# An attention and mixture-of-experts layer: expert results in two tensors, routing by ranks

## The diff under test

The results go to two tensors: the first 28 tiles in order of work to `yearly`, the other 19 to `ylate`. While tiles 30 to 45 run, GpSimd gathers for one block of 128 tokens per tile the rows that lie in `yearly` (others are out of bounds and skipped) into two buffers, and VectorE adds them with the gate `gke`, which is zero for a late result. The last loop gathers from `ylate` alone and adds with `gkl`. The two buffers take the place of constants (`misc`), which are cleared by a memset first. In the routing, masks come from a rank computed by pairwise comparison, the gates are computed behind the index chain, the product for the token table moves to GpSimd, four comparisons become one, and ScalarE's scaling for the table goes ahead of an exponential.

```diff
+EARLY = 28
...
-    y_d = nc.dram_tensor("yrows", [(NTILE - 1) * 128, D], F32, kind="Internal").ap()
+    ye_d = nc.dram_tensor("yearly", [EARLY * 128, D], F32, kind="Internal").ap()
+    yl_d = nc.dram_tensor("ylate", [(NTILE - 1 - EARLY) * 128, D], F32, kind="Internal").ap()
...
+    early = [misc[:, 1024 * i:1024 * (i + 1)] for i in range(2)]
...
# GpSimd
         load_gu(0)
         load_dn(0)
         load_gu(1)
-        po.wait_ge(route_v, route_v.all())
+        po.wait_ge(route_v, route_v.no("A"))
+        e.tensor_tensor(out=V1[:, :, NTILE:2 * NTILE], in0=A1, in1=rcst[:, R_TOK:R_TOK + 32].unsqueeze(2).broadcast_to([128, 32, NTILE]),
+                        op=ALU.mult).then_inc(values_done.at(), 1)
+        po.wait_ge(route_v, route_v.no("idxt"))
...
                 po.wait_ge(down_mm, down_mm.no(i - 1, 1))
                 load_dn(i - 1 + NSLOT)
+            t = i - EARLY - 2
+            if 0 <= t < NT:
+                for k in range(NY):
+                    last = max(n for n in range(EARLY) if n % NY == k)
+                    po.wait_ge(sent[k], sent[k].no(last))
+                po.wait_ge(route_v, route_v.all())
+                if t == 0:
+
+                    e.memset(misc[:], 0.0).then_inc(early_clear.at(), 1)
+                    po.wait_ge(early_clear, early_clear.all())
+                for k in range(2):
+                    if t >= 1:
+                        po.wait_ge(early_added, early_added.no(t - 1, k))
+                    e.indirect_dma_start(out=early[k], out_offset=None, in_=ye_d,
+                                         in_offset=bass.IndirectOffsetOnAxis(ap=idxe[:, 16 * k + t:16 * k + t + 1], axis=0),
+                                         bounds_check=last_early, oob_is_err=False).then_inc(got_early[k].at(t, by=16), 16)
...
-                e.indirect_dma_start(out=tail[2 * (t % 4) + k], out_offset=None, in_=y_d,
...
+                e.indirect_dma_start(out=tail[2 * (t % 4) + k], out_offset=None, in_=yl_d,
...
# VectorE, routing
-        def first_of_max(mask, values, top, what):
...
+        def ranks(rank, values, what):
+
+            d = prod[:, 0:256].rearrange("p (t e f) -> p t e f", e=4, f=4)
+            e.tensor_tensor(out=d, in0=values.unsqueeze(2).broadcast_to([128, NT, 4, 4]), in1=values.unsqueeze(3).broadcast_to([128, NT, 4, 4]),
+                            op=ALU.subtract).then_inc(route_v.at(what, "less"), 1)
+            dv.wait_ge(route_v, route_v.no(what, "less"))
+            d3 = prod[:, 0:256].rearrange("p (t n) -> p t n", n=16)
+            e.tensor_tensor(out=d3, in0=d3, in1=rcst[:, R_TIE:R_TIE + 16].unsqueeze(1).broadcast_to([128, NT, 16]), op=ALU.is_ge).then_inc(route_v.at(what, "ge"), 1)
+            dv.wait_ge(route_v, route_v.no(what, "ge"))
+            e.tensor_reduce(out=rank, in_=d, axis=AX.X, op=ALU.add).then_inc(route_v.at(what), 1)
...
+        ranks(rankg, rl[:, :, 0:4], "rankg")
+        after("rankg")
...
+        e.tensor_scalar(out=mg, in0=rankg, scalar1=0.0, scalar2=None, op0=ALU.is_equal).then_inc(route_v.at("mg"), 1)
...
+        ranks(ranke, sel, "ranke")
...
+        chosen(maskb[:, 0:256].rearrange("p (t e) -> p t e", e=16), 2.0, ALU.is_lt, "mask")
...
+        chosen(M12[:, 0], 0.0, ALU.is_equal, "M1")
+        after("M1")
+        chosen(M12[:, 1], 1.0, ALU.is_equal, "M2")
...
-        e.tensor_tensor(out=V1[:, :, NTILE:2 * NTILE], in0=A1, in1=rcst[:, R_TOK:R_TOK + 32].unsqueeze(2).broadcast_to([128, 32, NTILE]),
-                        op=ALU.mult).then_inc(route_v.at("values"), 1)
...
         e.tensor_tensor(out=idxt[:], in0=where, in1=empty, op=ALU.add).then_inc(route_v.at("idxt"), 1)
...
+        e.tensor_tensor(out=gke[:], in0=gk[:], in1=quo, op=ALU.mult).then_inc(route_v.at("gke"), 1)
+        after("gke")
+        e.tensor_tensor(out=gkl[:], in0=gk[:], in1=gke[:], op=ALU.subtract).then_inc(route_v.at("gkl"), 1)
...
# VectorE, at the end of tile iteration i
                 e.tensor_copy(out=yb[(i - 1) % NY][:, 512:1024], in_=ps[5][:]).then_inc(y_upper.at(i - 1), 1)
+            t = i - EARLY - 3
+            if 0 <= t < NT:
+                for k in range(2):
+                    dv.wait_ge(got_early[k], got_early[k].no(t))
+                    if k == 1:
+                        dv.wait_ge(early_added, early_added.no(t, 0))
+                    add_rows(t, k, early[k], gke).then_inc(early_added.at(t, k), 1)
```

More of the change, by code:

```diff
@@ L80 @@
 NTILE = NSLOT * PER
-R_IOTA, R_STRI, R_TOK, R_PRI, R_THR, R_LT, R_P = 0, 128, 256, 288, 292, 308, 564
-R_W = 566
+R_IOTA, R_TOK, R_THR, R_LT, R_P, R_TIE, R_SLOT = 0, 128, 160, 176, 432, 434, 450
+R_W = 454
+EARLY = 28
 def _make_consts():
@@ L100, in _make_route_consts @@
     c[:, R_IOTA:R_IOTA + 128] = np.arange(128)
-    c[:, R_STRI:R_STRI + 128] = p < np.arange(128)
     c[:, R_TOK:R_TOK + 32] = np.arange(32) % 16
-    c[:, R_PRI:R_PRI + 4] = 4 - np.arange(4)
+    e, f = np.arange(4)[:, None], np.arange(4)[None, :]
+    c[:, R_TIE:R_TIE + 16] = np.where(f < e, 0.0, np.where(f > e, 2e-38, 1.0)).reshape(1, 16)
+    c[:, R_SLOT:R_SLOT + 3] = PER * np.arange(1, 4)
     c[:, R_THR:R_THR + 16] = 128 * np.arange(16)
@@ L267, in build_program @@
     half = sb("half_sb", [128, 896], BF16)
[L268 to L271, removed]
+    misc = sb("misc", [128, 2048])
     lams = sb("lams", [128, 8])
@@ L282, in build_program @@
     idxt = sb("idxt", [128, NTILE], mybir.dt.int32)
-    idxy = sb("idxy", [128, 32], mybir.dt.int32)
+    idxe = sb("idxe", [128, 32], mybir.dt.int32)
+    idxl = sb("idxl", [128, 32], mybir.dt.int32)
+    gke = sb("gke", [128, 32])
+    gkl = sb("gkl", [128, 32])
     gk = sb("gk", [128, 32])
@@ L294, in build_program @@
     big = sb("big", [128, 49408], BF16)
+    par, full, rcst = misc[:, 0:P_W], misc[:, P_W:P_W + 256], misc[:, P_W + 256:P_W + 256 + R_W]
+    line = misc[0:32, 1280:1664]
     ident, blk, ones = half[:, B_ID:B_ID + 128], half[:, B_BLK:B_BLK + 128], half[:, B_ONE:B_ONE + 128]
@@ L466, in build_program @@
     sent = [signal(f"sent{i}") for i in range(3)]
+    got_early = [signal(f"got_early{i}") for i in range(2)]
+    early_added = signal("early_added")
+    early_clear = signal("early_clear")
+    values_done = signal("values_done")
     got_tail = [signal(f"got_tail{i}") for i in range(4)]
@@ L513, in bc4 @@
         return ap2.unsqueeze(2).broadcast_to([128, NT, 4])
-    pri = rcst[:, R_PRI:R_PRI + 4].unsqueeze(1).broadcast_to([128, NT, 4])
-    mg, eg, sel, m1 = (RT[:, 64 * i:64 * (i + 1)].rearrange("p (t g) -> p t g", g=4) for i in range(4))
-    m2 = RT[:, 256:320].rearrange("p (t g) -> p t g", g=4)
+    mg, eg, sel, ranke = (RT[:, 64 * i:64 * (i + 1)].rearrange("p (t g) -> p t g", g=4) for i in range(4))
+    rankg = RT[:, 256:320].rearrange("p (t g) -> p t g", g=4)
     gmax, sumg, pg, v1, v2, dd, e2, tmp1 = (RT[:, 320 + 16 * i:336 + 16 * i] for i in range(8))
@@ L556, in sp_program @@
         load_rows(1, 1)
-        e.dma_start(out=rcst[:], in_=rcst_d[:, :]).then_inc(got_rcst.at(by=16), 16)
+        e.dma_start(out=rcst, in_=rcst_d[:, :]).then_inc(got_rcst.at(by=16), 16)
         sp.wait_ge(aug_turned, aug_turned.all())
@@ L574, in sp_program @@
             sp.wait_ge(y_upper, y_upper.no(i))
-            e.dma_start(out=y_d[a * 128:(a + 1) * 128, :], in_=yb[i % NY]).then_inc(sent[i % NY].at(i, by=16), 16)
+            dst = ye_d[i * 128:(i + 1) * 128, :] if i < EARLY else yl_d[(i - EARLY) * 128:(i - EARLY + 1) * 128, :]
+            e.dma_start(out=dst, in_=yb[i % NY]).then_inc(sent[i % NY].at(i, by=16), 16)
         sp.wait_ge(out_stored, out_stored.all())
@@ L659, in pool_program @@
         last_token = e.to_reg(S - 1)
-        last_y = e.to_reg((NTILE - 1) * 128 - 1)
+        last_early = e.to_reg(EARLY * 128 - 1)
+        last_late = e.to_reg((NTILE - 1 - EARLY) * 128 - 1)
         def load_gu(i):
@@ L722, in pool_program @@
             for k in range(2):
-                e.indirect_dma_start(out=tail[2 * (t % 4) + k], out_offset=None, in_=y_d,
-                                     in_offset=bass.IndirectOffsetOnAxis(ap=idxy[:, 16 * k + t:16 * k + t + 1], axis=0),
-                                     bounds_check=last_y, oob_is_err=False).then_inc(got_tail[t % 4].at(t, k, by=16), 16)
+                e.indirect_dma_start(out=tail[2 * (t % 4) + k], out_offset=None, in_=yl_d,
+                                     in_offset=bass.IndirectOffsetOnAxis(ap=idxl[:, 16 * k + t:16 * k + t + 1], axis=0),
+                                     bounds_check=last_late, oob_is_err=False).then_inc(got_tail[t % 4].at(t, k, by=16), 16)
     def pe_program(pe):
@@ L763, in pe_program @@
                 for h in range(4):
-                    i = e.matmul(line_ps[h], lhsT=rbB[:, h, :], rhs=line[:, :], start=True, stop=True)
+                    i = e.matmul(line_ps[h], lhsT=rbB[:, h, :], rhs=line, start=True, stop=True)
                 i.then_inc(bias_mm.at(), 1)
@@ L1010, in pe_program @@
         i.then_inc(rank_mm.at(), 1)
```

(93 more changed lines are left out.)

## What the kernel has to compute

```python
def hierarchical_moe(h, w_gr, b_gr, w_er, b_er, w_gate, w_up, w_down):   # 2048 tokens of 1024 per core
    p_group = softmax(t @ w_gr + b_gr)                 # 4 groups
    g_idx = argmax(p_group); p_g = p_group[g_idx]
    e_logits = (t @ w_er + b_er).reshape(n_tok, 4, 4)
    sel = e_logits[g_idx]                              # 4 experts of the group
    top_v, top_i = top_k(softmax(sel), 2); top_v = top_v / sum(top_v)
    gates = one_hot(g_idx * 4 + top_i) * (p_g * top_v)
    y = sum over 16 experts e of gates[:, e] * ((silu(t @ w_gate[e]) * (t @ w_up[e])) @ w_down[e])
...
x = x + mixed(attention(norm(x))) @ w_out
x = x + memory_cross_attention(norm(x), norm(mem))
x = x + hierarchical_moe(norm(x))
```

## Baseline

| what | value |
|---|---|
| time, median of 3 runs | 1289.8 us (1287.63 to 1296.94) |
| the profiled execution: its own time / its span | 1294.48 us / 1292.3 us |
| spans of the 8 cores | 1269.4 to 1292.3 us |
| busy: TensorE / VectorE / ScalarE / GpSimd | 79% / 41% / 47% / 18% |
| chain that ended last, whole span: TensorE / DMA / VectorE | 64% / 14% / 9% |
| chain, 1080 us to the end: `DMA mixT<-yrows,idxy` / `DVE big L1568` | 27.5% / 4.9% |
| one late tile in that chain (start of one down stage to the next, 1085.88 to 1092.23) | 6.35 us |
| issue of the first gather in the tail to the end (1203.54 to 1292.3) | 88.8 us |
| one issue of a tail gather on GpSimd and the gap ahead of it | 0.99 us + 0.30 us |

### Profiler output for the unedited kernel

The page is one execution under the profiler, slowest core; times in us unless marked ns, Lnnn a source line. Parts: engine busy times, 40 slices in busy tenths (PEclk is TensorE's granted clock), DMA queues, the critical chain, the costliest instruction groups (busy, mean ns, idle before and its releaser), DMA issues.

```text
span 1292.3 us, 20335 instructions; the slowest of 8 cores (1269.4 to 1292.3 us)
## 1 busy us (share of the span) xinstructions
PE 1020.9 (79%) x7042; PEld 540.9 (42%) x7133; DVE 526.6 (41%) x872; ACT 605.2 (47%) x969; POOL 229.8 (18%) x269
## 2 busy tenths in 40 slices
PE   2899999988988888877999789916789999999100
PEld 1454445444555555543444235513344444444000
DVE  1444433354443443434654347781222222222354
ACT  2456888665657667662444573302223333333000
POOL 1011000000000000000000000025434444441442
PEclk9899999999989899898999799958999999999655
DMA  9594996656669999999836601139979886765797
GB/s 209 128 202 76 116 127 101 122 103 146 100 136 130 131 118 124 127 114 134 91 74 98 85 1 58 61 116 302 387 246 338 281 288 231 283 201 193 224 321 266
DMA packets 51714, 212.89 MB, mean 165 GB/s; under 512 B 14458, under 2 KB 15258, under 8 KB 39328
## 3 DMA queue, kind: packets, MB, share of 16 engines
q0 software_dynamic: 33568, 152.37, 59.6%
q1 hardware_dynamic: 15408, 50.37, 11.9%
q10 hardware_dynamic: 2640, 8.85, 1.7%
HBM read 332.92 MB, written 88.34 MB: 326 GB/s over the span
## 4 chain that ended last, share of the span: by engine, by line
PE 64%; DMA 14%; DVE 9%; issue 6%; ACT 4%; POOL 2%; another core or an unknown queue 0%; DVEq 0%; ACTq 0%; SPq 0%; POOLq 0%
PE ps L1040 11%; PE ps L809 8%; PE ps L923 8%; PE ps L900 7%; PE ps L1064 6%; DMA mixT<-yrows,idxy 5%; PE ps L948 4%; PE ps L876 3%; PE ps L871 3%; PE ps L782 3%; DMA mixT<-wgu,idxw 2%; DMA big<-x 2%; DVE sq L1370 2%; DMA big<-wvp 2%; PE ps L879 2%
## 5 line engine op out<-in xcount | busy, mean ns | idle before, releaser
L1143 ACT ACTIVATE et<-ps 128x1024 bf16<-128x1024 f32 x240 | 209.6, 895 | 106.5 <-PE ps L876 49.6
L900 PE MATMUL ps<-big,et 128*128 128x129 bf16 x1632 | 139.7, 227 | 27.0 <-DVE aux L1351 26.3
L900 PEld LDWEIGHTS ps<-big,et 128*128 128x128 bf16 x1632 | 104.6, 101 | 60.9 <-issue 59.5
L923 PE MATMUL ps<-wrall,mixT 128*128 128x512 bf16 x499 | 119.9, 392 | 11.4 <-DVE big L1385 6.4
L809 PE MATMUL ps<-mixT,wrall 128*128 128x512 bf16 x501 | 119.5, 379 | 2.1 <-DVE big L1324 1.5
L1081 ACT ACTIVATE et<-big 128x1024 bf16<-128x1024 f32 x50 | 52.7, 1055 | 115.1 <-DVE big L1385 92.6
L1207 ACT ACTIVATE rs<-ps 128x1024 bf16<-128x1024 bf16 x47 | 48.1, 1023 | 96.8 <-PE ps L1025 78.9
L1324 DVE SCALAR_TENSOR_TENSOR big<-ps,par_sb,rs 128x512 bf16<-128x512 f32 x64 | 48.0, 751 | 80.5 <-ACT rs L1131 80.4
L1551 DVE COPY bt<-ps 128x512 bf16<-128x512 bf16 x47 | 19.9, 424 | 148.8 <-PE ps L1048 148.8
L923 PEld LDWEIGHTS ps<-wrall,mixT 128*128 128x128 bf16 x512 | 50.1, 100 | 71.6 <-issue 18.9
L1216 ACT ACTIVATE sq<-ps 128x512 bf16<-128x512 f32 x47 | 28.1, 597 | 101.9 <-PE ps L1040 88.8
(11 more groups left out here) (224 smaller groups left out, 1721.5 us busy)
## 6 DMA issues: line engine op xcount, KB each, us to landing
wgu<-w_exp POOLq DMA_DIRECT2D x32, 1024.0 KB, 17.2
big<-x SPq DMA_DIRECT2D x32, 512.0 KB, 12.4
wdn<-w_exp POOLq DMA_DIRECT2D x16, 1024.0 KB, 17.7
yrows<-big SPq DMA_DIRECT2D x32, 512.0 KB
out<-big ACTq DMA_DIRECT2D x16, 512.0 KB, 9.1
yrows<-kTc SPq DMA_DIRECT2D x15, 512.0 KB
wrall<-wqk POOLq DMA_DIRECT2D x16, 256.0 KB, 10.2
hrows<-aux SPq DMA_DIRECT2D x16, 256.0 KB, 2.0
```

What stands on the lines that cost most here:

```text
L900: m = e.matmul(acc(c, t), lhsT=et[:, c, (i - i0) * 128:(i - i0 + 1) * 128], rhs=vaug[:, j, PAIRS[p][c], 0:129], start=(j == 0 and (t == 0 ...
L923: i = e.matmul(ps[u % ring], lhsT=mixT[:, c, t * 128:(t + 1) * 128], rhs=wsl[:, c, :], start=(c == 0), stop=(c == 7))
L1143: e.activation(out=et[:, :, 0:ncol], in_=psS[k % 2][:, :, 0:ncol], func=AF.Exp).then_inc(exp_done.at(p, n), 1)
```

## Forecast, written ahead of the run

The prediction took the traffic of the 16 DMA engines at the kernel's end as the bound. Tail -33, routing -2.5 and late tiles +14 summed to -21.5 us: 1268 us, 8 in 10 between 1249 and 1285.

## On the chip

The kernel now needs 1.4% more time.

The changed kernel took 1311.7 us (median of 4 runs, 1305.8 to 1313.3) against 1292.2 us before; the ratio is 1.0142 with a 95% interval of 1.009 to 1.0194. The profiled execution took 1313.3 us, the span of its slowest core 1311.6 us.

A forecast was written before the change was run, and what follows sets the result against it.

The forecast's parts named there:

- the charge of 14 us: Late tiles: two gathers and two adds in each of 16 tiles were to cost 14 us in all.
- -33 us for the tail: Tail: some 60% of gathered bytes leave it, so it takes 56 us, 33 us less.
- -2.5 us for the routing: Routing: fewer dependent VectorE operations and gates off the path start ranking matmul and first weight load about 2.5 us sooner.
- the loop of one buffer: Late tiles: with a single buffer per choice, add, issue and landing make a loop of about 6.5 us.
- The share of DMA time in the late tiles: Late tiles, kernel before: DMA at 97% in 1080 to 1120 us and 59% after.
- The case named as the other side: Late tiles and tail: every late tile waits behind weight loads, 3 us or more each; 48 us lost, ending at 1305 us.
- Its second half: Tail, in the opposing case: skipped rows still cost their share of the gather, so at most 33 us are gained.
- The predicted length of 56 us: Tail: 6.3 MB of gathers and 8.4 MB of stores, 52 us at 284 GB/s, plus some 4 us of latency.

## Afterwards

### Why the prediction was wrong

The main cause of the slowdown: the gathers of early results are issued into the same GpSimd queue as the weight loads of the late tiles, so they land late, and VectorE, TensorE and GpSimd wait for them in program order. That costs 43 us in the 16 late tiles, more than the 26.4 us that the tail gives back. With all adds but no early gathers the kernel took 1265.2 us, with them 1311.7 us.

- The step that failed is the charge of 14 us for what two gathers and two adds do to each of the 16 late tiles; it measured 43 us. The other terms, -33 us for the tail and -2.5 us for the routing, could not make up for that, and the forecast of 1268 us was passed by 44 us. The forecast took the loop of one buffer (add, issue, landing) as 6.5 us, hardly longer than a tile of 6.35 us, and the waits behind weights as rare. With the late weight loads left out the late tiles still took 7.8 us each, which is 16 us over 16 tiles: an early gather alone took 4.3 to 4.7 us to land (medians on four cores), beside the add of 1.28 us and the issues. With every row of the early gathers skipped, their place behind the weight loads still cost 28 us: one gather that moved nothing landed 15 us after its issue, 0.2 us behind a weight load issued ahead of it. In the changed kernel a single wait reached 15.2 us, more than two whole tiles.
- Within that charge the price of a stall was left out that TensorE pays after it. On the slowest core its granted clock was 1.00 in the late tiles before and with the gathers left out, and 0.87 to 0.96 with them. Busy time times the missing share of the clock, added up over the 1080 to 1240 us of the slowest core, gives an estimate of 8.8 us of the loss.
- The share of DMA time in the late tiles (0.97, then 0.59) was read as room for the gathers. After the change its mean was 0.61 to 0.86, and the mean misled: in the two stalls read in short steps the engines were full (0.99 and 1.00 in the changed kernel, 0.97 to 1.02 with every early row skipped) and nearly idle behind them (0.11 and 0.14), because GpSimd had waited too. Room on the mean does not shorten what is ahead of a gather in its queue.
- The case named as the other side, every late tile waiting and 48 us lost there, came near in its sum (43 us, 2.7 us a tile), though the loss lay in few long waits and many short ones. Its second half, skipped rows that keep the tail long, did not come, and so the kernel ended at 1311.7 us only by the tiles. A slowdown of over 1% had been given 0.08.
- The wait in VectorE's program is about half of the loss. With the adds left out and the gathers kept, the kernel took 1292.8 us: TensorE no longer waited for VectorE, but GpSimd waited 40.7 us for landings and sent the next weights late. Two buffers per choice, with all gathers and adds kept, gave 22 us (1289.7 us), a third little more (1286.1 us). What the last 21 us are stays open, and no run put the early gathers ahead of the weight loads.
- The tail was said to become 33 us shorter, since most gathered rows leave it. It became 26.4 us shorter (83.4 to 57.0 us from the first tail gather to the end, medians over the cores). Part of the difference is where it was counted from: 88.8 us was the longest tail of the eight cores. The predicted length of 56 us came out by luck, for it was the DMA that was to set it: in the chain that ended last, VectorE's adds of 1.28 us follow each other closely, and VectorE waited 12.2 us for gathers in the tail, where it had waited 45.8 us.
- The routing was said to start the weight loads 2.5 us sooner. From the first routing operation to the first weight load it took 2.84 us less. What it gave at the end of the tiles is not shown: with the early gathers left out the first tail gather came at 1198.6 us, against 1196.4 before, but that kernel also makes the adds in the late tiles.

The Trainium skill, "DMA: Bandwidth & Descriptors", section "Two DMAs through the same engine are not ordered", says that within one queue of one DMA engine descriptors start in order. The empty gather that landed 15 us after its issue, and 0.2 us after the weight load ahead of it, agrees with it.

### What to carry to other kernels

Before work is moved from a tail into a busy stage, count not only its bytes and its operations but what stands ahead of each transfer in its queue and who waits for its landing in program order. A buffer that is refilled once per step needs add, issue and landing in less than a step, with the longest transfer of the queue ahead of it; otherwise each step runs at the pace of the loop, as the late tiles did here at 7.8 us. Look at the DMA share in steps shorter than a step of the kernel, since a mean over several hides full stretches. Here the wait that came in exchange for the tail's gain fell on VectorE and GpSimd, which everything else follows, and the gain was lost.

### What the runs showed of the hardware

- GpSimd held VectorE up. The product that moved to GpSimd ran from 865.12 to 869.07 us; VectorE's comparison of 128x2048, which takes 2.29 us alone, took 4.86 us beside it and ended at 871.22 us, 2.15 us after GpSimd's end. So the comparison lost 2.57 us, more than the 1.75 us that the product had taken on VectorE before. TensorE's next matmuls idled 0.50 us ahead of their second half. The Trainium skill, "SBUF — State Buffer", section "Who interferes with whom", says that a VectorE instruction with two SBUF inputs contends with a GpSimd instruction that reads SBUF, and that the shared port pair is an exclusive lock; the times agree.
- A gather whose rows are all skipped is not free for who waits for it: issued at 1091.33 us behind weight loads, its add began at 1106.46 us, and the kernel with all early rows skipped took 1294.4 and 1299.0 us, against 1265.2 us without the gathers. Half of these gathers on one core landed within 2.1 us, where gathers with their rows took 4.7 to 5.3 us (medians).
- TensorE worked slower after a stall. It ran no matmul from 1180 to 1184 us; in the 4 us behind that its granted clock was 0.50 of full speed, which is 1.2 GHz, where it had been 1.00 (2.4 GHz) from 1176 to 1180 us.
